# Gate projections as Strassen's seven block products, with GpSimd's sums of weights, in one core's two-layer hybrid trunk

**Profiler page.** One profiled execution on the slowest core, in us unless ns is written; L12 is line 12 of the kernel. 1 busy time (PEld: TensorE's weight loads), 2 busy tenths in 40 slices (PEclk: granted clock), 3 DMA queues, 4 the chain that ended last, 5 costly groups with the idle time before them and its releaser, 6 DMA issues.

```text
span 1116.1 us, 14670 instructions
## 1 busy us (share of the span) xinstructions
PE 1018.2 (91%) x5952; PEld 689.9 (62%) x5952; DVE 505.7 (45%) x1143; ACT 302.8 (27%) x565; POOL 2.7 (0%) x10
## 2 busy tenths in 40 slices
PE   5899999999997999979979999999999989977676
PEld 3655658888786555535557555788888855533233
DVE  2134498687662434324231447865375244312224
ACT  3241221351403323223232212333331143212112
POOL 0000000000000000000000000000000000000000
PEclk9899999999998999989989999999999989989888
DMA  9881434575987779999996333555269569999993
GB/s 380 367 329 76 179 149 201 226 312 216 393 362 299 295 316 430 426 427 429 426 428 240 107 120 151 226 226 224 78 276 418 220 279 428 427 428 425 429 427 124
DMA packets 24252, 332.63 MB, mean 298 GB/s; under 512 B 2816, under 2 KB 3072, under 8 KB 4224
## 3 DMA queue, kind: packets, MB, share of 16 engines
q1 hardware_dynamic: 24192, 331.76, 72.3%
HBM read 330.70 MB, written 1.05 MB: 297 GB/s over the span
## 4 chain that ended last, share of the span: by engine, by line
PE 74%; DMA 18%; DVE 3%; ACT 2%; SPq 2%; issue 1%; another core or an unknown queue 0%; DVEq 0%
PE pair L574 16%; PE pair L630 13%; DMA extra<-in_w_down 11%; PE pair L722 8%; PE pair L892 7%; PE pair L859 4%; DMA extra<-in_w_gu 4%; PE pair L920 4%; PE pair L596 4%; PE pair L910 4%; DMA ring<-in_w_in 3%; PE pair L799 2%; PE pair L832 2%; PE pair L639 2%; SPq L481 2%; PE pair L753 1%
## 5 line engine op out<-in xcount | busy, mean ns | idle before, releaser
L574 PE MATMUL pair<-hT,ring 128*128 128x256 f32 x832 | 182.0, 380 | 0.0
L574 PEld LDWEIGHTS pair<-hT,ring 128*128 128x128 f32 x832 | 157.6, 190 | 23.5 <-issue 2.4
L630 PE MATMUL pair<-ring,hT 128*128 128x512 f32 (+1 forms) x384 | 150.9, 549 | 3.1 <-DVE gate L1322 3.1
L630 PEld LDWEIGHTS pair<-ring,hT 128*128 128x128 f32 x384 | 70.4, 190 | 73.3 <-issue 73.2
L892 PE MATMUL pair<-ring,qT 128*32 128x512 f32 x704 | 85.4, 624 | 17.0 <-DMA ring<-in_w_gu 17.0
L859 PEld LDWEIGHTS pair<-gate,hT 128*128 128x128 f32 x640 | 79.1, 202 | 19.7 <-issue 19.7
L1198 DVE SCALAR_TENSOR_TENSOR extra<-ring,cond,extra 128x512 f32<-128x512 f32 x112 | 84.2, 752 | 4.0
L859 PE MATMUL pair<-gate,hT 128*128 128x128 f32 x640 | 84.4, 288 | 1.8 <-DVE gate L1506 1.8
L892 PE MATMUL pair<-extra,qT 128*32 128x512 f32 x448 | 60.3, 671 | 19.2 <-DMA extra<-in_w_gu 19.2
L1577 DVE SCALAR_TENSOR_TENSOR xT<-pair,mod,xT 128x256 f32<-128x256 f32 x144 | 59.7, 477 | 22.9 <-PE pair L920 21.7
L920 PE MATMUL pair<-gate,bT 128*128 128x256 f32 x288 | 66.6, 384 | 0.0
(11 more groups left out here) (288 smaller groups left out, 1222.8 us busy)
## 6 DMA issues: line engine op xcount, KB each, us to landing
ring<-in_w_gu SPq DMA_DIRECT2D x38, 2048.0 KB, 24.1
extra<-in_w_gu SPq DMA_DIRECT2D x26, 2048.0 KB, 28.3
ring<-in_w_ada SPq DMA_DIRECT2D x24, 2048.0 KB, 12.0
ring<-in_w_down SPq DMA_DIRECT2D x21, 2048.0 KB, 30.8
ring<-in_w_in SPq DMA_DIRECT2D x14, 2048.0 KB, 35.5
ring<-in_w_gates SPq DMA_DIRECT2D x12, 2048.0 KB, 7.4
extra<-in_w_down SPq DMA_DIRECT2D x11, 2048.0 KB, 20.3
ring<-in_w_branch SPq DMA_DIRECT2D x6, 2048.0 KB, 7.4
```

The costliest lines, as they stand in the source:

```text
L574: m = mm(dst[:, j * S:(j + 1) * S], w[:, k, j * P:(j + 1) * P], rhs[:, k, :], start=k == 0, stop=k == KD - 1)
L630: m = mm(dst[:, 512 * t:512 * t + n], hT[:, k, t * P:t * P + P], w[:, k, :], start=k == 0, stop=k == KD - 1)
```

**Starting point.**

| | us |
|---|---|
| median of 3 runs | 1115.45 (1114.68 to 1117.15) |
| the profiled execution's own time | 1117.86 |
| its span | 1116.1 |
| TensorE (PE) busy in the span | 1018.2 (91%) |
| VectorE (DVE) busy | 505.7 (45%) |
| ScalarE (ACT) busy | 302.8 (27%) |
| GpSimd (POOL) busy | 2.7 (0%) |
| DMA, mean over the span | 298 GB/s |

**Task.**

```python
def rope(x, pos):
    ...
    cos = jnp.cos(ang)[:, :, None, :]
    sin = jnp.sin(ang)[:, :, None, :]
    xf = x.astype(F32)
    x1, x2 = xf[..., :half], xf[..., half:]
    return jnp.concatenate([x1 * cos - x2 * sin, x2 * cos + x1 * sin], -1).astype(x.dtype)

def mixer_block(h, pos, w_in, lower_bound, hgrn_norm_g, sinks, w_branch_a, w_branch_b, w_branch_c, w_out):
    proj = h @ w_in
    ...
    y_a = hgrn2_mixer(a_q, a_f, a_i, a_g, lower_bound, hgrn_norm_g)
    y_b = swa_sink_mixer(rope(heads(b_q, B_HEADS), pos), rope(heads(b_k, B_KV_HEADS), pos), heads(b_v, B_KV_HEADS), sinks)
    y_c = dsa_mixer(...)                       # 8 heads, top 64 of 256 keys by an indexer
    gates = jax.nn.sigmoid(gate_logits.astype(F32)).reshape(bn, s_len, N_BRANCHES, D_MODEL).astype(h.dtype)
    merged = (gates[:, :, 0] * (y_a @ w_branch_a)
              + gates[:, :, 1] * (y_b @ w_branch_b)
              + gates[:, :, 2] * (y_c @ w_branch_c))
    return merged @ w_out

def reference(...):
    for l in range(DEPTH):
        ...
        h = rms_norm(x, norm_attn_g[l]) * (1.0 + scale1) + shift1
        x = x + gate1 * mixer_block(h, ...)
        h = rms_norm(x, norm_ffn_g[l]) * (1.0 + scale2) + shift2
        x = x + gate2 * moe_ffn(h, ...)        # 32 experts in 8 groups, 2 chosen in one group
    return rms_norm(x, final_norm_g)
```

**Change tried.** Each gate unit takes tokens on the partitions: hT is cut into 2x2 blocks (512 channels by 128 tokens), the weight into 2x2 blocks (512 by 256), and the unit makes seven block products of 4 matmuls each, by Strassen's scheme in Winograd's form, where it had 32 matmuls. The four sums of hT's blocks (once in a layer) and the four of a unit's weight blocks (in place in the ring slot, one in extra3) are GpSimd's, as are the sums of products behind it, for which ScalarE copies the products out of PSUM. The sigmoids follow those sums. The branch projections come by tokens too, in matmuls of 512 columns, and merged is then turned back, 16 transposes a layer, ahead of the output projection. The sines of rope go to GpSimd. Four of the row sums share buffers, and extra3 is free for expert weights at the second turn of merged.

```diff
@@ -120,7 +120,7 @@
             free[RING] = (read_at[(l, "gC1")] + 0.5, (l, "colB"))
             free[RING + 1] = (read_at[(l, "gC0")] + 0.5, (l, "CS3"))
             free[RING + 2] = (read_at[(l, "gC1")] + 0.6, (l, "CV3"))
-            free[RING + 3] = (read_at[(l, "out1")], (l, "out1"))
+            free[RING + 3] = (read_at[(l, "out0")] + 0.5, (l, "mT1"))
         usable = range(SLOTS) if len(item) == 3 else range(RING)
         s = min(usable, key=lambda s: free[s][0])
         fills[s] += 1
...
@@ -162,8 +165,8 @@
                ("U2", 0), ("in3", 1), ("feat0", 2), ("feat1", 0), ("feat2", 1), ("feat3", 2), ("index0", 0),
                ("index1", 1), ("O", 2), ("adaB", 4), ("gA0", 0), ("gA1", 1), ("yaT", 2)]
             + attention_units("B", "A", 0) + attention_units("C", "B", 1)
-            + [("brC0", 2), ("brC1", 0), ("rbias", 3), ("out0", 1), ("out1", 2), ("rrows", 3), ("xt0", 0), ("xt1", 1), ("logits", 3), ("adaC", 4),
-               ("colC", 2), ("places", 3)])
+            + [("brC0", 2), ("brC1", 0), ("mT0", 1), ("rbias", 3), ("out0", 2), ("mT1", 1), ("out1", 0), ("rrows", 3), ("xt0", 1), ("xt1", 2),
+               ("logits", 3), ("adaC", 4), ("colC", 4), ("places", 3)])
 
 
 UNITS = [((l, name), area) for l in range(DEPTH) for name, area in layer_units(l)]
@@ -361,9 +364,19 @@
         yaT, ybT, ycT = bT, qT, kT
         rowbuf = words(bT, 512)
         rowsT = words(bT, S, 512)
-        sums = [words(kT, 512, 512 * i) for i in range(2)] + [words(extra0, 512, 512 * i) for i in range(8)]
+        kT_rows = [words(kT, 512, 512 * i) for i in range(2)]
+        low = [words(extra0, 512, 512 * i) for i in range(4)]
+        sums = kT_rows + low + [kT_rows[0], low[0], low[1], low[2]]
+
+        h_blocks = [[hT[:, 4 * b:4 * b + 4, t * P:(t + 1) * P] for b in range(2)] for t in range(TT)]
+        s1, s2, s4 = (words(extra0, 512, 2048 + 512 * i).rearrange("p (k t) -> p k t", k=4) for i in range(3))
+        s3 = h_blocks[1][0]
+        turned_w = words(extra3, 1024, 3072).rearrange("p (k n) -> p k n", k=4)
+        u2 = words(extra0, 256, 3584)
+        gate_tok = words(gate, KD * S).rearrange("p (t n) -> p t n", t=TT)
+        merged_tok = words(extra3, KD * S).rearrange("p (t n) -> p t n", t=TT)
         late_sums = [words(hT, 512, 512 * i) for i in range(2)]
-        unread = [words(gate, D, 1024), words(qT, D)]
+        unread = [words(hT, D, 1024), words(qT, D)]
 
         rt = words(gate, 8 * TT * NE).rearrange("p (i n) -> p i n", i=8)
         full_visits = words(gate, NG * NG, 512).rearrange("p (g n) -> p g n", g=NG)
...
         def slot3(item, k):
             return buffer(WHERE[item][0]).rearrange("p (k n) -> p k n", k=k)
+
+        def merged_rows(k):
+
+            return words(gate, S, 1024 * (k // 2 % 2) + 512 * (k // 4) + S * (k % 2))
+
+        def w_blocks(l, name):
+            w = slot3((l, name), KD)
+            return [[w[:, 4 * b:4 * b + 4, 256 * n:256 * n + 256] for n in range(2)] for b in range(2)]
+
+        def sides_of(name):
+
+            at = 2 * int(name[2]) + 1
...
                 elif name.startswith("ada"):
                     sp.wait_ge(*ada_read(before))
                 else:
...
@@ -496,15 +528,86 @@
 
         @block.gpsimd
         def _(gp):
+            G = nc.gpsimd
             gp.memset(condw[:], 0.0).then_inc(ev("condw_zeroed"), 1)
             gp.memset(ones[:], 1.0).then_inc(ev("ones_set"), 1)
             gp.memset(words(extra2, 1024, 3072), 0.0).then_inc(ev("intra_zeroed"), 1)
             gp.memset(unit_row[:], 0.0).then_inc(ev("unit_set"), 1)
             gp.wait_ge(ev("unit_set"), 1)
             gp.memset(unit_row[:, LAST_ROW:LAST_ROW + 1], 1.0).then_inc(ev("unit_set"), 1)
-            for l in range(1, DEPTH):
-                filled(gp, l, "norm1")
-                gp.memset(words(extra2, 1024, 3072), 0.0).then_inc(ev("intra_zeroed"), 1)
+            for l in range(DEPTH):
+                if l:
+                    filled(gp, l, "norm1")
+                    gp.memset(words(extra2, 1024, 3072), 0.0).then_inc(ev("intra_zeroed"), 1)
+                else:
+                    gp.wait_ge(ev("rope_table"), 2)
+                for name in ("in4", "in5", "in6", "in7"):
+                    taken(gp, l, name)
+                for half, to in ((heads[:, :, :, 0:32], sin_x1), (heads[:, :, :, 32:64], sin_x2)):
+                    G.tensor_tensor(to, half, sinT[:].unsqueeze(2).broadcast_to([P, TT, NHEADS, 32]), ALU.mult).then_inc(ev("sines"), 1)
+
+                def first_weights(name):
+                    s, fills, _ = WHERE[(l, name)]
+                    gp.wait_ge(ev(f"landed{s}"), 16 * fills)
+                    (b11, b12), _ = w_blocks(l, name)
+                    G.tensor_tensor(b12, b12, b11, ALU.subtract).then_inc(ev("t1_ready"), 1)
+
+                def second_weights(name):
+                    (_, b12), (_, b22) = w_blocks(l, name)
+                    gp.wait_ge(ev("t1_ready"), gate_count(l, name))
+                    if name != "gA0":
+                        filled(gp, l, GATES[GATES.index(name) - 1])
+                    G.tensor_tensor(turned_w, b22, b12, ALU.subtract).then_inc(ev("t2_ready"), 1)
+
+                def third_weights(name):
+                    (b11, _), _ = w_blocks(l, name)
+                    gp.wait_ge(ev("gate_p1"), gate_count(l, name))
+                    gp.wait_ge(ev("t2_ready"), gate_count(l, name))
+                    G.tensor_tensor(b11, turned_w, b11, ALU.subtract).then_inc(ev("t3_ready"), 1)
+
+                def fourth_weights(name):
+                    _, (b21, _) = w_blocks(l, name)
+                    gp.wait_ge(ev("gate_p6"), gate_count(l, name))
+                    gp.wait_ge(ev("t3_ready"), gate_count(l, name))
+                    G.tensor_tensor(turned_w, b21, turned_w, ALU.subtract).then_inc(ev("t4_ready"), 1)
+
+                def corner(name):
+
+                    at = 512 * int(name[2])
+                    q = [[gate_tok[:, t, at + 256 * n:at + 256 * n + 256] for n in range(2)] for t in range(TT)]
+                    n = gate_count(l, name)
+                    gp.wait_ge(ev("p15_copied"), n)
+                    gp.wait_ge(ev("p76_copied"), n)
+                    gp.wait_ge(ev("gate_added"), n - 1) if n > 1 else None
+                    G.tensor_tensor(u2, q[0][0], q[1][1], ALU.add).then_inc(ev("u2_ready"), 1)
+                    gp.wait_ge(ev("u2_ready"), n)
+                    G.tensor_tensor(q[1][1], q[1][0], q[0][1], ALU.add).then_inc(ev("v_ready"), 1)
+                    gp.wait_ge(ev("v_ready"), n)
+                    G.tensor_tensor(q[1][1], q[1][1], u2, ALU.add).then_inc(ev("corner_ready"), 1)
+
+                def sides(name):
+                    n = gate_count(l, name)
+                    gp.wait_ge(ev("sides_copied"), n)
+                    G.tensor_tensor(sides_of(name), sides_of(name), u2.unsqueeze(1).broadcast_to([P, 2, 256]), ALU.add).then_inc(ev("gate_added"), 1)
+
+                first_weights("gA0")
+                second_weights("gA0")
+                filled(gp, l, "feat3")
+                (a11, a12), (a21, a22) = h_blocks
+                n = 4 * l
+                G.tensor_tensor(s1, a21, a22, ALU.add).then_inc(ev("h_sums"), 1)
+                gp.wait_ge(ev("h_sums"), n + 1)
+                G.tensor_tensor(s2, s1, a11, ALU.subtract).then_inc(ev("h_sums"), 1)
+                G.tensor_tensor(s3, a11, a21, ALU.subtract).then_inc(ev("h_sums"), 1)
+                gp.wait_ge(ev("h_sums"), n + 3)
+                G.tensor_tensor(s4, a12, s2, ALU.subtract).then_inc(ev("h_sums"), 1)
+
+                third_weights("gA0"); fourth_weights("gA0"); first_weights("gA1"); corner("gA0")
+                second_weights("gA1"); third_weights("gA1"); sides("gA0")
+                fourth_weights("gA1"); corner("gA1"); sides("gA1")
+                for name in GATES[2:]:
+                    first_weights(name); second_weights(name)
+                    third_weights(name); fourth_weights(name); corner(name); sides(name)
 
         @block.tensor
         def _(pe):
...
@@ -573,6 +675,33 @@
                     for k in range(KD):
                         m = mm(dst[:, j * S:(j + 1) * S], w[:, k, j * P:(j + 1) * P], rhs[:, k, :], start=k == 0, stop=k == KD - 1)
                 m.then_inc(full_of(l, name), 1)
+
+            def seven(l, name):
+
+                landed((l, name))
+                dst = claim(l, name)
+                n = gate_count(l, name)
+                (b11, b12), (b21, b22) = w_blocks(l, name)
+                (a11, a12), (_, a22) = h_blocks
+
+                def product(at, x, y, first=False):
+                    for k in range(4):
+                        m = mm(dst[:, at:at + 256], x[:, k, :], y[:, k, :], start=first and k == 0, stop=k == 3, skip_group_check=True)
+                    return m
+                product(0, a11, b11, True).then_inc(ev("gate_p1"), 1)
+                pe.wait_ge(ev("t1_ready"), n)
```

(113 more changed lines are left out.)

**Predicted.** TensorE was taken to bound the stage of gates and attention. Matmuls -21.0, turns +4.2, waiting for states -3.1 and stalls +5 summed to -15 us, giving 1101 us, range 1088 to 1120.

**After the run.** The kernel now needs 4.6% more time.

The changed kernel takes 1167.07 us (median; 1164.26 to 1171.72) where the kernel before, beside it, took 1116.3 us: a ratio of 1.0457, with a 95% interval of 1.0432 to 1.0482. It is slower by 51 us, where 15 us less had been forecast. The profiled execution spans 1163.8 us, 47.7 more than before.

What follows compares the result with a forecast made beforehand.

Steps and rivals of the forecast that it cites:

- TensorE is the limit in this stage: Stage of gates and attention: TensorE holds it, 28.00 us of 28, against VectorE's 23.17 and DMA's 0.47.
- A gate unit loses 1.75 us, twelve lose 21: Gate units: 28 block products instead of 32, two passes each at 0.219 us; 1.75 us less per unit, 21.0 for twelve.
- The branches keep their time, the turns of merged add 4.2 us: Branch projections: same columns in wider pieces, no change; 32 turns of merged at 0.132 us add 4.2 us.
- The sines' move takes away 3.1 us of waiting: Rope's sines (2.02 us each) leave VectorE, states come earlier, and PE's 3.1 us wait for them goes.
- GpSimd keeps up if it is not over 1.9 times slower: Gate units: GpSimd's sums take 6.5 us at VectorE's rate beside 12.3 us of matmuls; close only between gA0 and gA1.
- 5 us of stalls: Allowance of 5 us for GpSimd's lag, nearly full VectorE, later rope and some 90 more waits in TensorE's queue.
- The clock: TensorE's matmuls: each pass costed at 182.0 / 832 = 0.219 us.
- An earlier end of the gates moves all the rest: Expert stage: DMA is full at 427 GB/s but fills slots freed earlier, so an earlier gate end should move it all.
- The strongest way to slower, 1135 us: Gate units: GpSimd-VectorE interference, waits for weight sums and scores, some 3 us in each of twelve; slower overall 0.19.

**Why the prediction was wrong.**

**The main cause.** While GpSimd runs an operation with two inputs from SBUF, a VectorE operation with two SBUF inputs that begins beside it stands still until it is done: one that began 2.2 us before the end of such a sum took 2.72 us in place of 0.75. The change put some 200 us of such GpSimd work beside a VectorE that was nearly full there (23.17 of 28 us busy before), VectorE came late, and TensorE waited for it: the two stretches of gates and attention, one in each layer, grew from 301.6 to 337.4 us, though their matmuls had been cut. With memsets of equal length in the place of the sums and every wait left in, VectorE's operation for the weighed sum of w_ada's rows fell back from 1200 to 752 ns and the two stretches to 294.4 us, the kernel to 1103 us (some 6 us of it through one expert visit fewer). Of the 43.0 us between 337.4 and 294.4, TensorE was idle for 31.4, and for 11.6 it was busy longer with the same number of matmuls, at a granted clock of 0.93 and 0.96 in the two stretches where the memsets left it at 1.00. And with as many sums added to the old kernel, for which nothing waited, that kernel went from 1116.8 to 1143.1 us. The Trainium skill (SBUF — State Buffer, "Who interferes with whom") says that a VectorE instruction with two SBUF inputs contends with a GpSimd instruction that reads SBUF, and not with one that only writes it. The traces agree on both halves: of the 112 operations of the weighed sum, the 54 that met a GpSimd sum took 1682 ns on average, and the 93 that met a memset took 752, as those that met nothing.

Point by point:

- *TensorE is the limit in this stage.* Right for the kernel before, but it was half of the picture: VectorE was busy for 23.17 of 28 us beside it, and its late end was what counted after the change.
- *A gate unit loses 1.75 us, twelve lose 21.* Right where nothing disturbs it: from the first matmul of gB0 to the next unit it was 226.02 - 212.21 = 13.81 us, and is 226.25 - 214.17 = 12.08.
- *The branches keep their time, the turns of merged add 4.2 us.* Right: with the new layout alone, plain matmuls in the gates and no work for GpSimd, the kernel took 1121.0 us against 1116.8.
- *The sines' move takes away 3.1 us of waiting.* Wrong in sum. That wait went, but GpSimd took 7.87 us for what VectorE did in 4.04, and its first weight sums then met rope's cosines (4.15 us in place of 2.02 each); TensorE waited 6.2 us for rope. With the sines back on VectorE the changed kernel took 1161.0 us, not 1167.1; but the profiled executions of the two differ by 1.2 us only, and the difference is the less sure for it.
- *GpSimd keeps up if it is not over 1.9 times slower.* Right, and not the question. It takes 2.33 to 2.36 us for 1024 elements when undisturbed, 1.9 times VectorE's 1.23, and TensorE waited for it directly for no more than 0.8 us, in its weight loads. The Trainium skill (GPSIMD Engine Reference, "Performance versus the Vector engine") has 1.96 for the ratio, and the sines came at 3.95 / 2.02 = 1.96. The sum costed whether GpSimd was in time, and not what it does to the engine beside it.
- *5 us of stalls.* This is the term that failed. By the forecast's own terms (-21.0 + 4.2 - 3.1) the rest is 47.7 + 19.9 = 67.6 us. With the memsets the two gate stretches were 7.2 us shorter than before: TensorE was busy there for 18.1 us less, which is the forecast's gain (21.0 less half of the turns, 2.1, makes 18.9), and idle for 10.8 us more. So some 11 us are waits of the new chain that the sums' reading does not make; the list of waits names ScalarE for 7.4 us (2.2 before), GpSimd's memsets for 2.4 and VectorE's row sums for 2.0. Another 43.0 us of the two stretches came and went with the sums: VectorE's lateness, and TensorE's clock behind it. The rest is mostly ahead of the gates, where the change cost 2.4 and 6.5 us and the memsets took back 5.0 and 7.5. By the memsets' run an engine that disturbed nobody would have gained about 8 us (1103 and the 6 us of the missing visit, against 1116.8; an estimate), and not 15.
- *The clock.* The forecast took a pass at 0.219 us throughout. Behind the 6.67 us wait of gB1 eight passes took 3.75 us, not 1.89, and over layer 0's gate stretch the granted clock was 0.93, where it had been 1.00. TensorE was busy for 148.97 us there, against 149.83 before, though it had some 8 us less work (140.78 us with the memsets): the waits were paid for twice.
- *An earlier end of the gates moves all the rest.* It held the other way round: what the stages lost went nearly whole into the end, and the expert stages themselves changed by 1.8 and 1.3 us.
- *The strongest way to slower, 1135 us.* It named the cause, two-input operations of GpSimd and VectorE in each other's way, with 3 us for each unit, and had too small a price and too small a chance. The profile before held a price: in 28 us, which is two gate units, VectorE had 4.8 us free, and GpSimd's sums for two units are 13 us even at VectorE's rate. Waits for the weight sums, the other half of that rival, came to 0.8 us.

Layer 0 lost 24.1 us in its gate stretch and layer 1 only 11.7. VectorE has ten row sums in layer 0 and six in layer 1; that this makes the difference is likely and was not tried. The sums that nothing waited for stretched the weighed sums of the old kernel by 25 us where the real ones did by 50: they took 1.89 us for 1024 elements alone, not 2.34, and met 35 of the 112 operations, not 54. How much of the difference in the kernels' times comes from that was not tried either.

**What to carry to other kernels.**

GpSimd's elementwise work is no free capacity beside a busy VectorE: count each of its operations with two SBUF inputs as a time in which VectorE's operations with two SBUF inputs stand still, and ask what then ends last there. Before moving work to an idle engine, put like work there with nobody waiting for it; the old kernel with such idle sums alone showed 26 us of loss. And an engine that is 83% busy in a stage, with its reading of PSUM queued behind long sums, as VectorE was here, has too little slack to lend.

**What the runs showed of the hardware.**

- One two-input GpSimd operation can hold back even a tiny VectorE operation: 128x4 elements took 2.00 us in place of 0.16, until GpSimd was done. Beside the same sums MAX8 (423 ns), reductions (1220 ns for 1024 elements) and the reading of the scores, which has one input in PSUM (684 ns), took as long as alone. GpSimd's sums were held back too: 2.34 us for 1024 elements alone, up to 4.01 beside rope.
- A one-input TENSOR_SCALAR from SBUF to SBUF did suffer: 481 ns before, 1125 on average in the changed kernel (1953 for the 7 of 16 that met a sum), and 630 on average with the memsets, which VectorE's two-input operations did not notice.
- TensorE's granted clock stood at its lower level for the first few us behind its waits of 4.3, 6.7, 7.4 and 11.0 us in the gate stretches, and the matmuls there took twice as long (eight passes 3.75 us, not 1.89); with the memsets in the place of the sums, which left none of these waits, it was 1.00 in both stretches.
